# Two of a depthwise convolution's eight channel chunks on GpSimd

## What was changed

Chunks 0 and 1 of the convolution move to GpSimd. There a tap is two instructions, a multiply by the parameter column into a new tile `tap` and an addition of `tap` to `Y`, each waited for before the next is issued; tap 0 is one instruction. Chunk 0 stands ahead of the copy of the index keys (`KI`) and of `q_stats`, chunk 1 is spread after `q_stats`, after the first two slopes and between the next ones. VectorE keeps chunks 2 to 7 with fewer taps per slab. TensorE waits for both engines ahead of the mean.

```diff
-    ops = [(2 * m + s, k) for m in range(HC // 2) for k in range(CONV_WIDTH) for s in range(2)]
+    ops = [(2 * m + s, k) for m in range(1, HC // 2) for k in range(CONV_WIDTH) for s in range(2)]
-    for w0, w1, taps in ((72, 86, 7), (86, 94, 8), (94, 98, 3), (98, 101, 8), (101, 102, 4), (102, 104, 7),
-                         (104, 106, 4), (106, 110, 6)):
+    for w0, w1, taps in ((72, 86, 5), (86, 94, 6), (94, 98, 2), (98, 101, 6), (101, 102, 3), (102, 104, 5),
+                         (104, 106, 3), (106, 110, 6)):
...
+        tap = sb("tap", [P, SEQ])
...
-        N_TAPS = HC * CONV_WIDTH
+        N_TAPS = (HC - 2) * CONV_WIDTH
...
+            def conv_taps(j, k0, k1):
+                for k in range(k0, k1):
+                    wcol = C_CW + j * CONV_WIDTH + k
+                    if k == 0:
+                        pool.wait_ge(u_done, 4)
+                        own(pool.tensor_scalar(Y[:, j, :], U[:, j, 0:SEQ], par[:, wcol:wcol + 1],
+                                               par[:, C_CB + j:C_CB + j + 1], ALU.mult, ALU.add))
+                        continue
+                    own(pool.tensor_scalar(tap[:], U[:, j, k:k + SEQ], par[:, wcol:wcol + 1], 0.0,
+                                           ALU.mult, ALU.add))
+                    own(pool.tensor_tensor(Y[:, j, :], Y[:, j, :], tap[:], ALU.add))
+                if k1 == CONV_WIDTH:
+                    pool.sem_inc(conv_pool, 1)
...
             clear(11)
+            conv_taps(0, 0, CONV_WIDTH)
             pool.wait_ge(z_free[KW1 % 2], KW1 // 2 + 2)
             pool.dma_start(KI[IDX_DIM:2 * IDX_DIM, :], KW[0:IDX_DIM, :]).then_inc(ki_in, 16)
             for w in range(Q1, K1):
                 q_stats(w)
+            conv_taps(1, 0, 12)
             pool.wait_ge(mask_ready, 1)
-            slopes(1)
+            slopes(1, range(0, 2))
+            conv_taps(1, 12, 23)
+            for i in range(4):
+                slopes(1, range(2 + i, 3 + i))
+                conv_taps(1, 23 + 2 * i, 25 + 2 * i)
+            slopes(1, range(6, HC))
...
                     pe.wait_ge(conv_seq, N_TAPS)
+                    pe.wait_ge(conv_pool, 2)
```

More of the change, by code:

```diff
@@ L213, in build @@
         logit, relu, score, mask_ready = sem("logit"), sem("relu"), sem("score"), sem("mask_ready")
-        conv_seq = sem("conv_seq")
+        conv_seq, conv_pool = sem("conv_seq"), sem("conv_pool")
         mean_mm, ln_sub, ln_sq, var_mm = sem("mean_mm"), sem("ln_sub"), sem("ln_sq"), sem("var_mm")
         ln_mul, ln_act, ln_out = sem("ln_mul"), sem("ln_act"), sem("ln_out")
-        N_TAPS = HC * CONV_WIDTH
+        N_TAPS = (HC - 2) * CONV_WIDTH
         block = ctx.enter_context(nc.Block())
```

## The computation

```python
def _conv_module(a, b, conv_w, conv_b, ln_g, ln_b):
    u = a * jax.nn.sigmoid(b)
    y = lax.conv_general_dilated(u, conv_w[:, None, :].astype(u.dtype), window_strides=(1,),
                                 padding=[(CONV_WIDTH - 1, 0)],
                                 dimension_numbers=('NWC', 'WIO', 'NWC'),
                                 feature_group_count=HALF)
    y32 = (y + conv_b).astype(jnp.float32)
    mu = jnp.mean(y32, axis=-1, keepdims=True)
    var = jnp.mean(jnp.square(y32 - mu), axis=-1, keepdims=True)
    y32 = (y32 - mu) * lax.rsqrt(var + EPS) * ln_g.astype(jnp.float32) + ln_b.astype(jnp.float32)
    return jax.nn.silu(y32).astype(a.dtype)
```

## Baseline

| | before |
|---|---|
| time, median of 3 runs | 979.12 us (978.25 to 981.34) |
| the profiled execution's own time | 977.49 us |
| its span in the profile | 975.7 us |
| TensorE (PE) busy | 938.4 us (96%) |
| VectorE (DVE) busy | 828.7 us (85%) |
| GpSimd (POOL) busy | 92.5 us (9%) |
| convolution taps on VectorE, L1444 | x240, 105.3 us busy, 547.9 to 783 us |
| slopes of the second layer on GpSimd, 128x384, L409 | x8, mean 1321 ns |
| mean matmul of `Y` on TensorE, L1188 | from 785.8 us |
| granted TensorE clock | 0.995 |

### Profiler output for the unedited kernel

How to read it: one execution, slowest core, us unless ns; L and a number is a source line. 1 busy time by engine, 2 the same in 40 slices (tenths; PEclk the granted TensorE clock), 3 DMA queues, 4 the chain that set the end, 5 groups by cost and what they waited for, 6 DMA issues and landing times.

```text
span 975.7 us, 18715 instructions
## 1 busy us (share of the span) xinstructions
PE 938.4 (96%) x7010; PEld 902.9 (93%) x7010; DVE 828.7 (85%) x1256; ACT 422.3 (43%) x726; POOL 92.5 (9%) x100
## 2 busy tenths in 40 slices
PE   2999999999999999999999999999999999999998
PEld 2887789999998999999999999999999989998887
DVE  5878959988999778989888898999999986878964
ACT  2220125444655444433444544444556555744331
POOL 1000000010110000121200000253011100000000
PEclk9999999999999999999999999999999999999999
DMA  9999989898876878899958655544555546688962
GB/s 366 409 399 400 375 285 333 298 334 332 326 283 234 294 258 314 326 357 357 346 197 292 212 185 172 176 157 148 172 178 190 173 160 208 196 316 288 363 225 76
DMA packets 78178, 261.27 MB, mean 268 GB/s; under 512 B 8464, under 2 KB 9104, under 8 KB 77856
## 3 DMA queue, kind: packets, MB, share of 16 engines
q1 hardware_dynamic: 72384, 240.90, 69.0%
q10 hardware_dynamic: 2880, 10.49, 2.7%
q0 software_dynamic: 2848, 8.99, 2.5%
HBM read 256.07 MB, written 4.19 MB: 267 GB/s over the span
## 4 chain that ended last, share of the span: by engine, by line
PE 56%; DVE 30%; DMA 7%; issue 3%; ACT 2%; SPq 1%; DVEq 0%; ACTq 0%
DVE wlo L1217 9%; PE bank L849 9%; PE bank L850 9%; PE bank L851 9%; DVE acc L1227 6%; PE bank L870 6%; DVE Y L1444 6%; DMA ada<-ada_units 6%; PE bank L907 4%; PE bank L994 4%; PE bank L996 4%; PE bank L997 4%; PE bank L868 3%; PE bank L941 1%; DMA Y<-ada_units 1%
## 5 line engine op out<-in xcount | busy, mean ns | idle before, releaser
L508 ACT ACTIVATE whi<-raw 128x1024 fp32r<-128x1024 f32 x256 | 270.0, 1060 | 376.5 <-PE bank L851 201.8
L1217 DVE TENSOR_TENSOR wlo<-raw,whi 128x1024 fp32r<-128x1024 f32 x256 | 311.8, 1235 | 63.3 <-ACT whi L508 62.1
L849 PE MATMUL bank<-hhi,whi 128*128 128x256 f32 x912 | 263.2, 289 | 2.9 <-DVE wlo L1217 1.2
L850 PE MATMUL bank<-hlo,whi 128*128 128x256 f32 x912 | 258.7, 284 | 0.0
L851 PE MATMUL bank<-hhi,wlo 128*128 128x256 f32 x912 | 258.6, 284 | 0.0
L1227 DVE SCALAR_TENSOR_TENSOR acc<-ada,cact,acc 128x1024 f32<-128x1024 f32 x144 | 187.2, 1300 | 25.9 <-DMA ada<-ada_units 15.5
L849 PEld LDWEIGHTS bank<-hhi,whi 128*128 128x128 f32 x912 | 175.6, 193 | 5.7 <-issue 3.1
L850 PEld LDWEIGHTS bank<-hlo,whi 128*128 128x128 f32 x912 | 175.8, 193 | 0.1
L851 PEld LDWEIGHTS bank<-hhi,wlo 128*128 128x128 f32 x912 | 175.5, 192 | 0.0
L994 PE MATMUL bank<-whi,hhi 128*128 128x256 f32 x512 | 146.7, 287 | 0.0
L996 PE MATMUL bank<-whi,hlo 128*128 128x256 f32 x512 | 144.8, 283 | 0.0
(11 more groups left out here) (198 smaller groups left out, 1238.0 us busy)
## 6 DMA issues: line engine op xcount, KB each, us to landing
raw<-w_slabs SPq DMA_DIRECT2D x260, 512.0 KB, 4.7
ada<-ada_units SPq DMA_DIRECT2D x160, 512.0 KB, 6.6
raw<-w_slabs ACTq DMA_DIRECT2D x20, 512.0 KB, 7.4
V<-ada_units SPq DMA_DIRECT2D x16, 512.0 KB, 10.8
Y<-ada_units SPq DMA_DIRECT2D x16, 512.0 KB, 12.2
X<-xT SPq DMA_DIRECT2D x1, 2048.0 KB, 12.5
x_dram<-X POOLq DMA_DIRECT2D x4, 512.0 KB, 8.4
outT<-X POOLq DMA_DIRECT2D x3, 512.0 KB, 5.2
```

The source lines that it names most:

```text
L508: act.activation(whi[:, slot], raw[:, slot], ACT.Copy).then_inc(hi_done, 1)
L849: mm(out, whi[:, s, k, :], ahi[:, c, :], start=(c == 0), stop=False)
L850: mm(out, whi[:, s, k, :], alo[:, c, :], start=False, stop=False)
L1217: dve.tensor_tensor(wlo[:, s], source, whi[:, s].bitcast(F32), ALU.subtract)\
```

## On the chip

Run time went up by 1.4%.

The changed kernel takes 993.6 us (median of 4 runs, 991.5 to 994.6) against 978.8 us before (978.3 to 981.3): ratio 1.0143, 95% interval 1.0118 to 1.0168. It is 1.4% slower: 14.8 us were added, where the forecast had 6.

The account below looks back on a forecast made before the run. The prediction took TensorE and VectorE as close rivals, VectorE full beside the index logits and TensorE busy to the end afterwards. It summed 979 - 4 (logit slabs) + 3 (slabs 72 to 85) + 4 (mask) + 3 (late taps) = 985 us, range 973 to 996.

Parts of the forecast that it names:

- TensorE and VectorE are close rivals from slab 72 on: Slabs 72 to 109: at 600 us TensorE sets the pace, VectorE busy 17.99 of 20 us; beside the index logits VectorE is full.
- The additions take from VectorE what the change gives, about 34 us against 25: Sixty GpSimd additions cost VectorE 0.56 us each, 34 us; the 62 taps taken away free 25 us, so no net relief.
- Slabs 72 to 85 lose 3 us: GpSimd's taps cost VectorE 1.3 to 1.6 us a slab for 0.8 relieved, with 0.6 of room: 0.2 a slab, 3 lost.
- The logit slabs gain 4 us: Slabs 86 to 93: VectorE sheds two taps, 0.8 of 6.93 us a slab; TensorE's own work estimated at 6.4, 4 us gained.
- The 12 taps ahead of the mask lose 4 us: Around the mask, 12 chunk 1 taps meet a VectorE with 0.4 of 20 us free, one tap less a slab: 4 us lost.
- The last 19 taps lose 3 us: The 19 GpSimd taps after the slopes were put at another 3 us lost.
- Chunk 0 ends near 622 us, late for the key copy: GpSimd, at an estimated 2.4 us a tap, ends chunk 0 near 622 us, about in time for the sums.
- The way to the other side: GpSimd's operations mostly miss slowed VectorE work, loss under 1 us, slabs 86 to 93 give 4 us: 975 us; chance of faster 0.22.

## Review

### Why the prediction was wrong

The forecast was 985 us, 6 more than before; the kernel took 993.6. The idea that GpSimd's work costs VectorE more than it is relieved of was right. The step that failed most is the last term of the sum: the last 19 taps on GpSimd, behind the mask, were put at 3 us and cost 11.3, and the 4 us of gain beside the index logits did not come.

The main cause, shown: GpSimd's multiplies and additions of 256 columns and VectorE's taps and `wlo` halves, which read two tiles in SBUF, hold each other up. Taking 62 of its 248 taps away from VectorE saved it 22.1 us of busy time (828.7 to 806.6 us, with GpSimd's part left out), and GpSimd's 122 instructions in their place added 33.5 us (806.6 to 840.1). With GpSimd's part left out the kernel took 976.9 us, with it 993.6, and with all eight chunks on VectorE and GpSimd's part beside them 1009.8.

- *TensorE and VectorE are close rivals from slab 72 on.* Right. From slab 72 to 84 VectorE was idle for 5.1 us before and for 0.5 after; the matmuls in the 20 us from 580 fell from 169 to 145. With GpSimd's taps left out they were 169 again.
- *The additions take from VectorE what the change gives, about 34 us against 25.* Right in size: 33.5 against 22.1 us, in part by luck. The sum put 0.56 us on each of 60 additions and left the multiplies open; with one kind alone on GpSimd an addition cost 0.37 us and a multiply 0.15, and the two errors nearly cancelled.
- *Slabs 72 to 85 lose 3 us.* Near: 4.6 us (77.2 against 72.6 us from the writing of the fourth `U` tile, near 544 us, to the copy of the index keys at slab 84).
- *The logit slabs gain 4 us.* Wrong. The prediction read 20.00 of 20 us busy as VectorE setting the pace, took 6.93 us for a slab and estimated TensorE's own work at 6.4. The stretch from the key copy to the square of the last query slab, number 92, took 52.9 us before and after, and 52.8 with six taps a slab and GpSimd's taps left out. The squares of the query slabs come 6.7 us apart in all of these (46.7 us over seven): TensorE needs them itself. VectorE had been exactly full without being the limit.
- *The 12 taps ahead of the mask lose 4 us.* Wrong: with the 19 taps behind them left out, the time from that last square to the mean of `Y` was 0.3 us longer than with no GpSimd tap at all, and 1.7 shorter than before. The 12 taps did hold up VectorE's own taps and `wlo` halves (827 and 1517 ns), but not the selection of the mask (`MAX8` 406 ns, 409 before), and TensorE wasn't waiting: the mask came 3.9 us later than without them, the first scores only 0.3.
- *The last 19 taps lose 3 us.* This is the term that was mis-sized most: 11.3 us, between the last query square and the mean of `Y` (9.3 less the 2.0 that the relief gave in this stretch). With them left out the kernel took 984.0 us in place of 993.6. Up to the first scores of the attention 6.6 us go (77.8 us from the last query square, against 71.2 without these taps); VectorE is busy for 19.42 of the 20 us from 720 there, and TensorE does 149 matmuls where it did 169. Through the heads another 4.7 us go (49.7 us from the first scores to the mean, against 45.0), and what stands out in the trace is one late result: the scaled probabilities stood behind held-up taps and a `wlo`, TensorE waited 3.78 us for them, and the granted clock was 0.50 for about 7 us, 11 matmuls in 2 us in place of 19. How the 4.7 us split between the wait and the clock no run shows. Without the late taps its longest such wait was 0.6 us and the clock stayed at 1.00. The prediction summed busy time and never asked what TensorE waits for there.
- *Chunk 0 ends near 622 us, late for the key copy.* Wrong, without a price: it ended at 611 us. A GpSimd tap took about 2.0 us, not 2.4 (56.6 us of multiplies, 53.8 of additions and 10.7 of handoffs over 60 taps), and GpSimd waited 11.6 us for the keys.

The forecast's 6 us were 3 - 4 + 4 + 3. Between the fourth `U` tile and the mean of `Y`, the two traces show 4.6 + 0 + 9.6 = 14.2, and the 9.6 are, by the kernels with GpSimd's taps or only the late ones left out, 2.0 gained by the relief, 0.3 lost by the 12 taps and 11.3 by the last 19. The way to the other side, that most of GpSimd's operations would fall where VectorE isn't slowed, did not happen: GpSimd's part made VectorE busy for 33.5 us longer, and the logit slabs had nothing to give.

### What to carry to other kernels

Moving elementwise work from VectorE to GpSimd isn't free of VectorE's time when VectorE's own instructions beside it read two SBUF tiles: here 62 taps of 0.36 us busy time (22.1 us) were bought with 33.5 us. Price each GpSimd instruction by what a VectorE instruction beside it is stretched by, and look for a place where VectorE has idle time or where no result of VectorE is awaited. A full engine is not yet the limit: before crediting relief, see whether TensorE's count of matmuls in that stretch is already all that it can do. Beside a chain that goes to and fro between engines, as a softmax does, look for the single late result; here a wait of 3.78 us came with about 7 us at half the clock.

### What the hardware showed that was not expected

- GpSimd's additions came in two sizes, 51 at 0.73 to 0.79 us and 9 at 1.58 to 1.59, with none between; its multiplies took 0.48 to 2.39 us. Beside them a tap on VectorE, 0.48 us alone, took up to 0.97. (The taps of 1.3 us, one a slab, stand beside the index logits in the kernel before as well.)
- What VectorE does decides whether it is held up: beside the same 12 taps of GpSimd its own taps took 827 ns in place of 480, while `MAX8` and `MATCH_REPLACE8`, which read one tile, took 406 and 409 as before.
- The holding up of VectorE vanished with the width: 120 instructions of 8 columns cost it nothing (taps at 517 ns as without them), while they themselves took 575 and 413 ns on average.
- Around a stand of TensorE of 3.8 us the granted clock fell to 0.50 and stayed there until about 765 us, 6 us after it had work again. With a stand of 4.9 us, in the kernel with all eight chunks on VectorE and GpSimd's part beside them, it fell too; in the kernel before, with 1.7 us at most, it did not.
